# Gate and up projections of a two-layer trunk by seven half-size products in place of eight

## What was changed

In each block gate and up (two columns of tiles of 128, contraction 1024 in two halves of 512, tokens in two halves of 272) are each taken as a product of two by two blocks by Strassen's scheme in Winograd's form: 7 products of 512 x 128 x 272, where before there were 8. A half-size product is 12 matmuls, so gate and up take 14 x 12 = 168 matmuls a block, where before there were 192; down keeps its 96. Four sums of weights for gate and four for up (128x512 each) are formed on VectorE in every block, and fourteen sums of products (128x272), which also bring the result from PSUM; ScalarE copies two products out. Scaling by the norm reads SBUF, no longer PSUM. Weights are split in halves of 128x512 (18 a block: 14 for gate and up, 4 for down, where before there were 6 of 128x1024), in a ring of nine slots, from four raw slots. At the start of each stage sums of x (S1, N2, S4, S3) are formed and split as well. The order of the output chunks of w_o is changed to 0, 4, 1, 5, 2, 6, 3, 7. In the code B11, B21, B22 are blocks of the weights, T1 to T4 sums of them, A11, A12, A22 blocks of the input, S1 to S4 and N2 sums of it, D the halves of the down weights.

```diff
+OPERAND = dict(B11='A11', T2='N2', B21='A12', T3='S3', T1='S1', T4='A22', B22='S4')
+FIRST_BANK = (0, 2, 1, 3, 4, 5, 6, 7, 4, 5, 6, 7, 4, 5)
+LATER_BANK = (0, 1, 2, 3, 4, 5, 6, 7, 0, 1, 2, 3, 4, 5)
+FIRST = [n + m for n in ('B11', 'T4', 'B21', 'T2', 'T3', 'T1', 'B22') for m in 'gu']
+FIRST[1], FIRST[2] = FIRST[2], FIRST[1]
+LATER = [n + m for m in 'gu' for n in ('B11', 'T2', 'B21', 'T3', 'T1', 'T4', 'B22')] + ['D00', 'D10', 'D01', 'D11']
+unit_slot = lambda c: c % 6 if c < 28 else WO_SLOT[c - 28]
...
+                def half(q, j, free):
+
+                    i = j + 1 if q < 14 else j if q < 18 else j + 2
+                    hi_half(inst, LATER[q % 18], ring_slot(14 + q), i, free)
+
...
+            def lo_half(inst, name, n, nth):
+
+                hold(pool, "pool", halves_hi, inst * S_FFN + nth)
+                slot = ring_slot(n)
+                pool.tensor_tensor(ring_lo[:, slot, :], half_src(name), ring_hi[:, slot, :].bitcast(F32), ALU.subtract).then_inc(halves_split, 1)
...
+            def sums_of_x(l, ph, c):
+
+                at0, b = (2 * l + ph // 2) * 12 + 3 * c, c % 2
+                dve.wait_ge(g2_done, (2 * l + ph // 2) * 4 + c + 1)
+                dve.scalar_tensor_tensor(st[:, b, 0, :], xT[:, c, HT:TOK], gain(l, ph, c), st[:, b, 0, :], ALU.mult, ALU.add).then_inc(x_sums, 1)
+                dve.wait_ge(x_sums, at0 + 1)
+                dve.scalar_tensor_tensor(st[:, b, 1, :], xT[:, c, 0:HT], gain(l, ph, c), st[:, b, 0, :], ALU.mult, ALU.subtract).then_inc(x_sums, 1)
+                dve.wait_ge(x_sums, at0 + 2)
+                dve.scalar_tensor_tensor(st[:, b, 2, :], xT[:, c + 4, 0:HT], gain(l, ph, c + 4), st[:, b, 1, :], ALU.mult, ALU.add).then_inc(x_sums, 1)
+
...
+                low, high = raw4(2 * m), raw4(2 * m + 1)
+                b11, b21, b12, b22 = low[:, 0:512], low[:, 512:1024], high[:, 0:512], high[:, 512:1024]
+                for kind in kinds:
+                    if kind == 'T3':
+                        dve.wait_ge(f_loaded[2 * m + 1], ffn_loads(inst, 2 * m + 1, 'B', i))
+                        dve.tensor_tensor(t3[m][:, :], b22, b12, ALU.subtract).then_inc(t_done[m], 1)
+                    elif kind == 'T1':
+                        dve.wait_ge(f_loaded[2 * m], ffn_loads(inst, 2 * m, 'B', i))
+                        dve.wait_ge(t_done[m], t_count(inst, i, 'T3'))
+                        dve.tensor_tensor(b12, b12, b11, ALU.subtract).then_inc(t_done[m], 1)
+                    elif kind == 'T2':
+                        dve.wait_ge(t_done[m], t_count(inst, i, 'T1'))
+                        dve.tensor_tensor(t2[m][:, :], b12, b22, ALU.subtract).then_inc(t_done[m], 1)
+                    else:
+                        if i is 0:
+                            dve.wait_ge(halves_split, inst * S_FFN + (3 if m and inst else 2 if m else 1))
+                        else:
+                            dve.wait_ge(halves_split, inst * S_FFN + (22 if m else 15) - 18 + 18 * i)
+                        dve.wait_ge(t_done[m], t_count(inst, i, 'T2'))
+                        dve.tensor_tensor(b11, b21, t2[m][:, :], ALU.add).then_inc(t_done[m], 1)
+
+            ABC = ('T3', 'T1', 'T2')
 
...
+                def sum_u2(m, bank, tile, p1):
+
+                    dve.wait_ge(tiles, tile)
+                    dve.wait_ge(p1_read, s0 + p1)
+                    dve.tensor_tensor(u2[m][:, :], ps[:, bank, 0:HT], p1s[:, m, :], ALU.add).then_inc(sums, 1)
+
...
+                def sum_c22_u4(m, bank, tile, after):
+
+                    dve.wait_ge(tiles, tile)
+                    dve.wait_ge(sums, after)
+                    dve.tensor_tensor(out[m][:, 1, HT:TOK], ps[:, bank, 0:HT], p1s[:, m, :], ALU.add).then_inc(sums, 1)
+                    dve.tensor_tensor(u2[m][:, :], ps[:, bank, 0:HT], u2[m][:, :], ALU.add).then_inc(sums, 1)
+
...
+                def scaled(m, after0, after1):
+
+                    done = (gr_done, up_done)[m]
+                    dve.wait_ge(sums, after0)
+                    dve.tensor_tensor(out[m][:, 0, :], out[m][:, 0, :], rms[:, :], ALU.mult).then_inc(done, 1)
+                    dve.wait_ge(sums, after1)
+                    dve.tensor_tensor(out[m][:, 1, :], out[m][:, 1, :], rms[:, :], ALU.mult).then_inc(done, 1)
...
+                def block(j, buf, first=False, last=False):
+                    i, tj, si = j + 1, t0 + 14 + 22 * j, sb + 14 + 14 * j
+                    sum_u2(0, 1, tj + 2, 3 + 2 * j)
+                    if first:
+                        gate_times_up(0, 0)
+                        gate_times_up(0, 1)
+                    dve.wait_ge(gu_done, s0 + 2 + 2 * j)
+                    sum_c11(0, 2, tj + 3, 3 + 2 * j)
+                    weight_sums(inst, 1, i, ('T4',))
+                    sum_u3(0, 3, tj + 4, si + 2)
+                    sum_c22_u4(0, 4, tj + 5, si + 3)
+                    if first:
+                        act_low(0, 0, 0)
+                        act_low(0, 0, 1)
+                    sum_c21(0, 5, tj + 6, si + 3)
+                    sum_c12(0, 6, tj + 7, si + 5)
+                    scaled(0, si + 6, si + 7)
+                    sum_u2(1, 0, tj + 9, 4 + 2 * j)
+                    dve.wait_ge(act_ready, s0 + 2 + 2 * j)
+                    sum_c11(1, 1, tj + 10, 4 + 2 * j)
+                    sum_u3(1, 2, tj + 11, si + 9)
+                    sum_c22_u4(1, 3, tj + 12, si + 10)
+                    sum_c21(1, 4, tj + 13, si + 10)
+                    sum_c12(1, 5, tj + 14, si + 12)
+                    if not last:
+                        weight_sums(inst, 0, j + 2, ABC)
+                    scaled(1, si + 13, si + 14)
                     for c in range(KC):
-                        add_chunk(j, t0 + 12 * j + 9, c)
-
-                with dve.Fori(0, (FB - 1) // 2) as jj:
-                    step(2 * jj, 1)
-                    step(2 * jj + 1, 0)
-
-                for c in range(KC):
-                    add_chunk(FB - 1, t0 + T_FFN - 7, c)
-                    if nxt[1] == 0 and nxt[0] < DEPTH and c % 2:
-                        low_x(*nxt, c - 1)
-                    if c >= 2:
-                        add_square(norm_no(*nxt), c - 1)
-                add_square(norm_no(*nxt), KC - 1)
+                        add_chunk(j, tj + 15, c, c)
+                        if c == 0 and not last:
+                            weight_sums(inst, 0, j + 2, ('T4',))
+                        if c in (1, 2):
+                            gate_times_up(i, c - 1)
+                        if c in (4, 5):
+                            act_low(i, buf, c - 4)
+                    if not last:
+                        weight_sums(inst, 1, j + 2, ABC)
+
...
+                    for c in range(4):
+                        add_chunk(FB - 1, tile, 2 * c, c, 0)
+                        add_chunk(FB - 1, tile, 2 * c + 1, c + 4, 0)
+                        difference(*nxt, c, st[:, c % 2, 3, :])
+                        sums_of_x(*nxt, c)
+                        low_a(*nxt, c)
+                        low_s3(*nxt, c, st[:, c % 2, 3, :])
+                    for c in range(1, KC):
+                        add_square(norm_no(*nxt), c)
...
+            def half_product(name, bank, slot, ks):
+
+                for k in ks:
+                    xh, xl = a_chunk(OPERAND[name[:-1]], k)
+                    wh, wl = (w[:, slot, P * k:P * (k + 1)] for w in (ring_hi, ring_lo))
+                    for n, (w, x) in enumerate(((wh, xh), (wh, xl), (wl, xh))):
+                        ins = pe.matmul(ps[:, bank, 0:HT], w, x, start=k == 0 and n == 0, stop=k == 3 and n == 2)
+                return ins
+
...
+                def product_of(q, j):
+
+                    halves_ready(inst, 15 + q + 18 * j)
+                    if q in (0, 2, 4):
+                        pe.wait_ge(x_updates, xb - 2 + q // 2 + 8 * j)
+                    if q in (2, 3, 4, 5):
+                        pe.wait_ge(sums, sb + 9 + q + 14 * j)
+                    elif q == 8:
+                        pe.wait_ge(p1_read, s0 + 3 + 2 * j)
+                    elif q > 8:
+                        pe.wait_ge(sums, sb + 14 + (1, 2, 3, 5, 6)[q - 9] + 14 * j)
+                    half_product(LATER[q], LATER_BANK[q], ring_slot(14 + q), range(4)).then_inc(tiles, 1)
+
+                def down(i, j, first_slot, buf, order, last=False):
+
+                    halves_ready(inst, S_FFN if last else 32 + 18 * j)
                     pe.wait_ge(act_ready, s0 + 2 * i + 2)
                     for c in range(KC):
-                        p = c % 4
-                        if c >= 4 or i is FB - 1:
+                        p, oc = (c if last else c + 3) % 4, order[c]
+                        if c >= 4:
                             pe.wait_ge(x_updates, xb + 8 * i + c - 3)
+                        elif last:
+                            pe.wait_ge(x_updates, xb + 8 * i - 8 + (6, 7, 8, 8)[c])
                         else:
```

(139 more changed lines are left out.)

524 lines of the change are left out of this document (369 added, 155 removed).

## The program it belongs to

```python
def _rmsnorm(x, g):
    xf = x.astype(jnp.float32)
    xf = xf * lax.rsqrt(jnp.mean(xf * xf, axis=-1, keepdims=True) + EPS)
    return (xf * g.astype(jnp.float32)).astype(x.dtype)

def _swiglu(h, wg, wu, wd):
    return (jax.nn.silu(h @ wg) * (h @ wu)) @ wd
...
def reference(...):
    for l in range(DEPTH):
        xp = xp + 0.5 * _swiglu(_rmsnorm(xp, norm_ffn1[l]), ffn1_gate[l], ffn1_up[l], ffn1_down[l])
        xs = xs + 0.5 * _swiglu(_rmsnorm(xs, norm_ffn1[l]), ffn1_gate[l], ffn1_up[l], ffn1_down[l])
...
        out_p, conv_p, pool_p, k_p, v_p, i_p = _mix(_rmsnorm(xp, norm_mix[l]), w_in[l], ...)
        xp = xp + out_p
...
        xp = xp + 0.5 * _swiglu(_rmsnorm(xp, norm_ffn2[l]), ffn2_gate[l], ffn2_up[l], ffn2_down[l])
        xs = xs + 0.5 * _swiglu(_rmsnorm(xs, norm_ffn2[l]), ffn2_gate[l], ffn2_up[l], ffn2_down[l])
...
```

## Baseline

| quantity | before |
| --- | --- |
| time, median of 3 runs | 2399.72 us (2396.26 to 2400.28) |
| the profiled execution's own time | 2395.91 us |
| span of the profile | 2394.0 us |
| granted TensorE clock, mean | 0.99 |
| TensorE busy | 2316.4 us, 97% of the span |
| VectorE busy | 1041.3 us, 43% |
| GpSimd busy | 951.1 us, 40% |
| ScalarE busy | 745.0 us, 31% |
| L1418, the splitting product, on the chain that ended last | 83% of the span |

### Profiler output for the unedited kernel

How to read it: one execution, slowest core, us unless ns; L and a number is a source line. 1 busy time by engine, 2 the same in 40 slices (tenths; PEclk the granted TensorE clock), 3 DMA queues, 4 the chain that set the end, 5 groups by cost and what they waited for, 6 DMA issues and landing times.

```text
span 2394.0 us, 49628 instructions
## 1 busy us (share of the span) xinstructions
PE 2316.4 (97%) x19159; PEld 2209.4 (92%) x19159; DVE 1041.3 (43%) x1894; ACT 745.0 (31%) x1113; POOL 951.1 (40%) x507
## 2 busy tenths in 40 slices
PE   7999999999998999999999999999999899999998
PEld 7999999889765999999999999988996589999998
DVE  5323324589363432332442332354965614332334
ACT  4222222532453422222242122135225525222223
POOL 3443433356503343343443443433762034344342
PEclk9999999999999999999999999999999999999999
DMA  4433423223677132232322333322328842233231
GB/s 133 122 91 99 106 85 94 59 65 91 211 261 237 54 102 75 89 98 71 111 79 86 105 94 86 96 65 63 82 84 284 269 154 78 73 96 89 77 96 55
DMA packets 333242, 261.38 MB, mean 109 GB/s; under 512 B 35126, under 2 KB 286768, under 8 KB 333104
## 3 DMA queue, kind: packets, MB, share of 16 engines
q1 hardware_dynamic: 330814, 254.60, 36.1%
q0 software_dynamic: 1920, 4.59, 0.5%
q10 hardware_dynamic: 386, 0.52, 0.1%
HBM read 250.86 MB, written 8.85 MB: 108 GB/s over the span
## 4 chain that ended last, share of the span: by engine, by line
PE 91%; SPq 3%; ACT 2%; DVE 1%; DMA 1%; issue 1%; POOL 0%; DVEq 0%; POOLq 0%; ACTq 0%
PE ps L1418 83%; PE ps L1714 2%; SPq L472 1%; PE ps L1815 1%; PE ps L1734 1%; PE ps L1804 1%; SPq L469 1%; PE ps L1796 1%; DMA kp<-in_cache_k 1%; DMA vp<-in_cache_v 1%; PE ps L1578 1%; PE ps L1773 0%; SPq L405 0%; PE ps L1591 0%; DVE rms L1052 0%
## 5 line engine op out<-in xcount | busy, mean ns | idle before, releaser
L882 POOL TENSOR_TENSOR w_lo<-raw,w_hi 128x1024 fp32r<-128x1024 f32 (+1 forms) x336 | 811.1, 2427 | 1313.4 <-ACT w_hi L571 1308.6
L1418 PE MATMUL ps<-h_hi,w_hi 128*128 128x272 f32 x3904 | 803.1, 290 | 23.6 <-POOL w_lo L882 9.4
L1418 PE MATMUL ps<-h_lo,w_hi 128*128 128x272 f32 x3904 | 799.0, 289 | 0.8 <-DVE cat L1317 0.8
L1418 PE MATMUL ps<-h_hi,w_lo 128*128 128x272 f32 x3776 | 784.1, 289 | 0.0
L1418 PEld LDWEIGHTS ps<-h_hi,w_hi 128*128 128x128 f32 x3904 | 612.6, 189 | 32.1 <-issue 25.4
L1418 PEld LDWEIGHTS ps<-h_lo,w_hi 128*128 128x128 f32 x3904 | 613.4, 190 | 2.6 <-issue 2.6
L1418 PEld LDWEIGHTS ps<-h_hi,w_lo 128*128 128x128 f32 x3776 | 592.5, 190 | 0.0
L571 ACT ACTIVATE w_hi<-raw 128x1024 fp32r<-128x1024 f32 (+1 forms) x336 | 340.3, 1038 | 267.4 <-DMA raw<-in_ffn_gate 178.5
L1107 DVE SCALAR_TENSOR_TENSOR xT<-ps,xT 128x544 f32<-128x544 f32 x352 | 250.8, 722 | 175.2 <-PE ps L1418 174.0
L621 ACT ACTIVATE silu<-silu 128x544 f32<-128x544 f32 x88 | 58.0, 660 | 759.0 <-DVE silu L1095 759.0
L1418 PE MATMUL ps<-act_hi,w_lo 128*128 128x272 f32 x1408 | 291.4, 288 | 0.0
(11 more groups left out here) (240 smaller groups left out, 1576.3 us busy)
## 6 DMA issues: line engine op xcount, KB each, us to landing
raw<-in_ffn_gate SPq DMA_DIRECT2D x88, 512.0 KB, 3.8
raw<-in_ffn_up SPq DMA_DIRECT2D x88, 512.0 KB, 3.8
raw<-in_ffn_down SPq DMA_DIRECT2D x88, 512.0 KB, 3.6
kp<-in_cache_k SPq DMA_DIRECT2D x128, 256.0 KB, 3.3
vp<-in_cache_v SPq DMA_DIRECT2D x128, 256.0 KB, 4.8
raw<-in_w_in SPq DMA_DIRECT2D x48, 512.0 KB, 3.7
raw<-in_w_o SPq DMA_DIRECT2D x16, 512.0 KB, 7.4
kipages<-in_cache_kidx SPq DMA_DIRECT2D x128, 32.0 KB, 1.8
```

The source lines that it names most:

```text
L882: pool.tensor_tensor(w_lo[:, c % 6, 0:n], raw[:, c % 3, 0:n], w_hi[:, c % 6, 0:n].bitcast(F32), ALU.subtract).then_inc(units_split, 1)
L1418: ins = pe.matmul(out[:, hf, :], w, x[:, HT * hf:HT * (hf + 1)], start=first and w is w0 and x is xh, stop=last and w is w1)
```

## A guess before measuring

TensorE was taken to set the time in the SwiGLU stages, with VectorE and GpSimd fitting in 33 us a block: 2400 - 132 (matmuls) + 12 (waits) + 22 (starts) = 2300 us, range 2272 to 2345 us.

## Measured

The edit cost 4.4% of the run time.

| quantity | before | after |
| --- | --- | --- |
| time, median of 4 runs each | 2400.0 us (2396.26 to 2404.1) | 2504.14 us (2502.91 to 2510.97) |
| ratio | | 1.0439, 95% interval 1.0414 to 1.0465 |
| span of the profile | 2394.0 us | 2502.7 us |
| granted TensorE clock, mean | 0.99 | 0.959 |
| TensorE / VectorE / GpSimd / ScalarE busy | 97 / 43 / 40 / 31% | 91 / 70 / 59 / 39% |

A forecast was written before the change was run, and what follows sets the result against it.

The forecast's parts named there:

- 24 matmuls out of each of 44 blocks: Gate and up on TensorE: 1056 matmuls at 125 ns fewer, 132 us saved, a block at 33.0 us.
- 0.36 forecast: VectorE, each block: fourteen sums of products of 272 columns at 0.36 us each, 5.0 us.
- 0.7 forecast: VectorE, each block: eight sums of weights of 512 columns at about 0.7 us each, 5.6 us.
- GpSimd's 23.2 us: GpSimd, each block: 18 low halves at 1287 ns, said to fit in 33 us on average.
- VectorE's 27 us: VectorE, each block: about 23 us, near 27 us if operations from SBUF stretch, said to fit in 33 us.
- 0.3 us of wait a block: Down projection: TensorE waits for VectorE's adds that free the banks, 0.3 us a block, 12 us in all.
- the rival: SwiGLU blocks: VectorE's SBUF work and GpSimd's don't overlap, block some 37 us, kernel about 2465 us; chance of slower 0.08.
- The starts: Starts of the four stages: sums of x formed and split before the third pair of products, 22 us allowed for all four.

## Afterwards

### Why the prediction was wrong

The forecast was 2300 us, 4% faster; the kernel takes 2504 us, 4.4% slower than before.

**What held.** The change does take 24 matmuls out of each of 44 blocks at 125 ns, 132 us; the gate and up part of a steady block runs at TensorE's full pace, 21.2 us. In runs that left out either a quarter of GpSimd's low halves or all but 16 columns of VectorE's sums of weights, the whole steady block came to 33.1 us, as forecast, and the kernel to 2380.2 and 2375.9 us. The per-operation times were near: sums of products 0.44 us (0.36 forecast), sums of weights 0.69 us alone (0.7 forecast).

**The main cause: the added work was weighed against the block, engine by engine, where it forms a ring through both.** The prediction put GpSimd's 23.2 us and VectorE's 27 us beside 33 us, found that both fit, and allowed 0.3 us of wait a block, 12 us in all. That step failed: TensorE waits in every down projection, 15.3 us for the 96 matmuls that need 12.0, 120 us in 36 blocks. For GpSimd's low halves are made in order; the load of the next gate columns goes into slots that its last splits of down weights free; VectorE's sums wait for that load, and the scalings, the adds that free TensorE's banks and the sums of the up weights stand behind them in its queue; and GpSimd's next low half waits for those last sums. In the changed kernel one round of this is ten low halves, 13.9 us, the load, 5.1 us, 21 operations of VectorE without a gap, 16.7 us, and ScalarE's high half, 0.9 us: 36.5 us, which is the block. A shorter stretch on either engine takes the loss of the steady blocks away: with GpSimd's low halves over 384 of 512 columns and nothing else changed, the kernel took 2380.2 us, 124 us less; with VectorE's sums of weights over 16 columns, 128 us less. That VectorE waits at the load ahead of its adds looked like the cause in the first trace and was not: with two of the adds put ahead of the sums of weights in VectorE's queue the kernel took 2490.8 us, 13 us less, and the wait moved to another place.

**The conflict of VectorE and GpSimd was read as partial, and it is whole.** The prediction took a multiply of 1.04 us beside GpSimd and 0.72 us alone as a stretch by some 45% and set the rival, that the two engines' work doesn't overlap, at a block of 37 us and a chance of 8%. In the trace of before a GpSimd operation ended 0.45 us after that multiply had started, and the multiply then took the rest of its 1.04 us, 0.59 us: it had waited for the end. The GpSimd operation that started in the meantime took 2.88 us where the one before it took 2.38, so it had waited for the multiply. In the changed kernel, where GpSimd works without gaps, a scaling with two inputs in SBUF took 1.82 us on average and 0.72 us while GpSimd waited, a low half 1.49 us and 1.29; sums with one input in PSUM took 0.44 us beside GpSimd and without it. The Trainium skill, page "SBUF — State Buffer", section "Who interferes with whom", says that a VectorE instruction with two SBUF inputs contends with a GpSimd instruction that reads SBUF, and that the one behind is blocked for the whole of the other. By that page the trace agrees: the 1.82 us is the 0.72 us plus most of a 1.29 us low half.

With the sums' time kept (a reciprocal of constants in place of most columns) and their reading all but gone, the kernel took 2441.8 us: of the 128 us that the sums of weights cost in all, 66 are their time, and of the other 62, which go with their reading SBUF beside GpSimd, up to 10 are time that the stand-ins lacked. The whole conflict can be estimated from starts 1.25 us apart for low halves, 0.73 us for sums and 0.64 us for VectorE's other operations where each runs undisturbed: without it the ring would be 12.5 + 5.1 + 14.1 + 0.9 = 32.6 us, just below TensorE's 33.1. By this estimate ring and conflict are both needed for the loss in the steady blocks; no run shows this. That the rival's 37 us came near the measured 36.4 us is luck: it adds all of GpSimd's work to VectorE's, whereas the two take turns only in part of the ring, and 5.1 us of it are a load.

**The starts were mis-sized.** 22 us were allowed for the four; they cost 94 us over what their matmuls need (78.0, 58.7, 66.8 and 58.7 us for 42.1 us each), and 61 us over before, 85 us if the 24 us of matmuls that the change takes out of them are counted as won. VectorE is busy 69.2 of the first 78.0 us, 19.05 of the 20 us from 20 to 40 us. TensorE's long waits in it end with low halves of GpSimd (4.9, 5.7 and 4.3 us) and with a copy of VectorE from PSUM (5.4 us), and each of the four starts ends in a wait of 3.8 to 4.3 us for a low half ahead of its first down projection. The granted clock adds to it: at TensorE's waits there it fell to 1.2 GHz, a mean of 0.59 of full speed from 20 to 40 us (0.83 before) and 0.78 over the whole of this start. The forecast had neither the last hand-over between layers (13 us) nor the longer way through the mixing stages and into the second stages (19 us), where TensorE waits 6.8 and 7.1 us for the split of the input, 1.8 us before. Why the starts cost this much is read from the traces alone, and whether their order could be mended was not tried.

### What to carry to other kernels

When work is moved from the bounding engine to others, follow one buffer round: what frees it, what loads it, who works on it and who frees it again. The stretches of that ring, on every engine and with the load between them, have to add up to less than the new block; each engine's busy share says little, and that one engine's work and waits add up to the block proves nothing. Where VectorE operations with two SBUF inputs meet GpSimd operations that read SBUF, price them as taking turns (here 0.72 us became up to 1.82). A stall seen in one queue is the cause only if moving it changes the time.

### What the runs showed of the hardware

GpSimd and VectorE take turns where both have work with two SBUF inputs: in the changed kernel from 217.85 to 223.06 us three low halves took 1.73, 1.77 and 1.77 us and the two multiplies between the adds 1.17 and 1.18 us, where they take 1.29 and 0.72 us alone. The adds into xT (one input in PSUM) took 0.71 us throughout.

TensorE's clock can fall behind short waits. In eight steady blocks of the changed kernel TensorE has one long wait, of 1.5 to 2.3 us, in each down projection. Behind three of them, of 2.0, 1.9 and 2.3 us (they end at 144.7, 253.8 and 363.4 us), the granted clock fell to 0.50, the lower level of 1.2 GHz; behind the other five, the longest of 1.95 us, it was not. Over the eight blocks it was 0.98, and 0.91 in single stretches of 20 us. In the run with the adds first, with waits of at most 1.6 us, and in the run with the reciprocals, at most 1.3 us, it was 1.00 over the same stretch, as in the three runs without a wait there. The mean over the kernel fell from 0.99 to 0.959.
